# First attention of a two-block kernel: the causal mask applied by products and selections behind the scores, not by matmuls into them

### What is the reference?

```python
def stick_breaking_core(q, k, v):
    ...
    for start in range(0, seq, QBLK):            # QBLK = 128
        end = start + QBLK
        z = jnp.einsum('bhtd,bhsd->bhts', qf[:, :, start:end], kf[:, :, :end]) * scale
        earlier = jnp.arange(end)[None, :] < jnp.arange(start, end)[:, None]
        log_keep = jnp.where(earlier, jax.nn.log_sigmoid(-z), 0.0)
        csum = jnp.cumsum(log_keep, axis=-1)
        log_w = jax.nn.log_sigmoid(z) + (csum[..., -1:] - csum)
        w = jnp.where(earlier, jnp.exp(log_w), 0.0)
        outs.append(jnp.einsum('bhts,bhsd->bhtd', w, vf[:, :, :end]))
```

### Which lines change?

The mask matmuls and their two constants go. The masked blocks of keep are now multiplied by a strict 0/1 mask on VectorE, three products a head, between making keep and splitting it. The weights are cleared on and below the diagonal by GpSimd, three selections a head, behind the exponential; pv waits for the selections of both heads. The order of GpSimd's weight splits in the attention is written out, with the selections of head 0 ahead of the split of unit u + 4 and those of head 1 behind it.

```diff
-            pe.wait_ge(mask_made, 5)
+            pe.wait_ge(mask_made, 2)
 
             def pv(g, bank=1):
 
-                pe.wait_ge(sb_w, 2 * g + 2)
+                pe.wait_ge(sb_cleared, 2 * g + 2)
                 pe.wait_ge(sb_v, g + 1)
...
                         for h in range(2):
-                            pe.matmul(scores(h)[:, o:o + n], k[64 * h:64 * h + 64, i * P:(i + 1) * P],
-                                      q[64 * h:64 * h + 64, SEQ - n:SEQ], start=(part == 0 and i != 3), stop=False,
-                                      skip_group_check=True)
-                for h in range(2):
-                    for o, n in DIAGONALS:
-                        mm = pe.matmul(scores(h)[:, o:o + n], ident_r[:], never[:].rearrange("p a n -> p (a n)")[:, 0:n],
-                                       start=False, stop=False, skip_group_check=True)
-                    mm.then_inc(sb_scored, 1)
+                            mm = pe.matmul(scores(h)[:, o:o + n], k[64 * h:64 * h + 64, i * P:(i + 1) * P],
+                                           q[64 * h:64 * h + 64, SEQ - n:SEQ], start=(part == 0 and i != 3), stop=False,
+                                           skip_group_check=True)
+                            if part == (2 if g else 0) and i == 2:
+                                mm.then_inc(sb_scored, 1)
...
             act.activation(suffix[:], C("suffix"), ACT.Copy).then_inc(mask_made, 1)
             act.activation(every[:], C("all"), ACT.Copy).then_inc(mask_made, 1)
-            act.activation(ident_r[:], ident, ACT.Copy).then_inc(mask_made, 1)
-            act.activation(never[:, 0, :], C("never"), ACT.Copy).then_inc(mask_made, 1)
-            act.activation(never[:, 1, :], C("never"), ACT.Copy).then_inc(mask_made, 1)
...
-            splits(0, UNITS_OF["sb"] + AHEAD)
+            def cleared(g, h):
+
+                pool.wait_ge(sb_w, 2 * g + h + 1)
+                for o, n in DIAGONALS:
+                    m = soft[h][:, o:o + n].rearrange("p (a n) -> p a n", n=P)
+                    ins = pool.affine_select(m, m, pattern=[[0, n // P], [1, P]], compare_op=ALU.is_gt, fill=0.0, base=0,
+                                             channel_multiplier=-1)
+                ins.then_inc(sb_cleared, 1)
+
+            for u in range(4):
+                split_lo(u)
+            for g in range(PAIRS):
+                u, last = PAIR_UNIT[g], g == PAIRS - 1
+                split_lo(u + 2)
+                split_lo(u + 3)
+                cleared(g, 0)
+                if not last:
+                    split_lo(u + 4)
+                cleared(g, 1)
+                for n in range(u + 5, u if last else PAIR_UNIT[g + 1] + 2):
+                    split_lo(n)
...
                     link(dve.scalar_tensor_tensor(out=keep[:], in0=scores(h)[:, 0:SCORES], scalar=0.0, in1=soft[h][:],
                                                   op0=ALU.max, op1=ALU.add))
+                    strict = C("strict")
+                    for o, n in DIAGONALS:
+                        d = keep[:, o:o + n].rearrange("p (a n) -> p a n", n=P)
+                        chain[0] += 1
+                        dve.tensor_tensor(d, d, strict.unsqueeze(1).to_broadcast([P, n // P, P]), ALU.mult).then_inc(link_s, 1)
+                    dve.wait_ge(link_s, chain[0])
                     link(dve.tensor_copy(keep_hi[h][:], keep[:]))
```

More of the change, by code:

```diff
@@ L76 @@
 HB = 64
-CONST_WIDTHS = [("ident", P), ("mean", P), ("heads", P), ("suffix", P), ("all", P), ("never", P), ("strict", P),
+CONST_WIDTHS = [("ident", P), ("mean", P), ("heads", P), ("suffix", P), ("all", P), ("strict", P),
                 ("levels", (len(LEVELS) + 1) * HB), ("scan", SEQ)]
@@ L121, in build_block @@
         every = at("every", [P, P], 24.5, F32R)
-        never = at("never", [P, 2, P], 25, F32R)
-        ident_r = at("ident_r", [P, P], 31, F32R)
         tmp = at("tmp", [P, 2, SEQ], 101.5)
@@ L389, in build_block @@
         sb_w = sem("sb_w")
+        sb_cleared = sem("sb_cleared")
         sb_qk_lo = sem("sb_qk_lo")
@@ L3277, in lay_out @@
         np.eye(P, dtype=f32), np.full((P, P), 1.0 / D, f32), (r // HD_A == c // HD_A).astype(f32),
-        -(r >= c).astype(f32), np.full((P, P), -1.0, f32), (r >= c) * f32(-2.0 ** 100), (r < c).astype(f32),
+        -(r >= c).astype(f32), np.full((P, P), -1.0, f32), (r < c).astype(f32),
         *[((r % HB // b % 2 == 0) & (c[:, :HB] // b == r % HB // b + 1)).astype(f32) for b in LEVELS],
```

### Where does the old version spend its time?

One profiled execution on the slowest core, in us unless ns is written; L12 is line 12 of the kernel. 1 busy time (PEld: TensorE's weight loads), 2 busy tenths in 40 slices (PEclk: granted clock), 3 DMA queues, 4 the chain that ended last, 5 costly groups with the idle time before them and its releaser, 6 DMA issues.

```text
span 1400.2 us, 24701 instructions
## 1 busy us (share of the span) xinstructions
PE 1380.7 (99%) x9656; PEld 1166.3 (83%) x9656; DVE 793.9 (57%) x970; ACT 701.4 (50%) x1215; POOL 798.1 (57%) x599
## 2 busy tenths in 40 slices
PE   8999999999999999999999999999999999999998
PEld 6888888687889888888888987788888888999987
DVE  5566665547646433333544766634459956877732
ACT  6555555436436544444422369555555434444543
POOL 4444444257336666565665465864356864765782
PEclk9999999999999999999999999999999999999999
DMA  5222222132131132322233313210013222333232
GB/s 213 91 89 77 80 86 76 57 108 91 61 121 61 61 106 90 103 91 96 100 105 106 105 62 105 76 33 4 4 61 135 91 90 91 106 101 101 99 106 75
DMA packets 34222, 123.04 MB, mean 88 GB/s; under 512 B 3792, under 2 KB 4304, under 8 KB 34000
## 3 DMA queue, kind: packets, MB, share of 16 engines
q1 hardware_dynamic: 33408, 119.51, 25.4%
q10 hardware_dynamic: 720, 2.20, 0.4%
HBM read 119.59 MB, written 2.10 MB: 87 GB/s over the span
## 4 chain that ended last, share of the span: by engine, by line
PE 86%; DVE 4%; issue 3%; POOL 3%; ACT 2%; DMA 0%; SPq 0%; ACTq 0%; POOLq 0%; DVEq 0%
PE ps L592 16%; PE ps L594 16%; PE ps L593 16%; PE ps L1461 3%; PE ps L1463 3%; PE ps L1462 3%; POOL w_lo L2270 2%; PE ps L1529 1%; PE ps L1530 1%; PE ps L1531 1%; PE ps L714 1%; PE ps L727 1%; PE ps L699 1%; PE ps L966 1%; PE ps L981 1%
## 5 line engine op out<-in xcount | busy, mean ns | idle before, releaser
L2270 POOL TENSOR_TENSOR w_lo<-stage,w_hi 128x512 fp32r<-128x512 f32 x378 | 560.3, 1507 | 390.1 <-ACT w_hi L1560 389.7
L592 PE MATMUL ps<-x_hi,w_lo 128*128 128x512 f32 x712 | 281.1, 395 | 0.0
L594 PE MATMUL ps<-x_hi,w_hi 128*128 128x512 f32 x712 | 277.5, 390 | 0.0
L593 PE MATMUL ps<-x_lo,w_hi 128*128 128x512 f32 x712 | 277.4, 390 | 0.0
L1560 ACT ACTIVATE w_hi<-stage 128x512 fp32r<-128x512 f32 x378 | 216.2, 622 | 60.1 <-DMA stage<-w 45.1
L592 PEld LDWEIGHTS ps<-x_hi,w_lo 128*128 128x128 f32 x712 | 133.7, 188 | 30.7 <-issue 2.6
L594 PEld LDWEIGHTS ps<-x_hi,w_hi 128*128 128x128 f32 x712 | 133.6, 188 | 28.2
L593 PEld LDWEIGHTS ps<-x_lo,w_hi 128*128 128x128 f32 x712 | 133.8, 188 | 27.6 <-issue 1.0
L2782 DVE SCALAR_TENSOR_TENSOR conv<-ps,vcol,conv 128x511 f32<-128x511 f32 x44 | 32.9, 749 | 132.7 <-ACT conv L1780 132.7
L2454 POOL TENSOR_TENSOR w_lo<-stage,w_hi 128x512 fp32r<-128x512 f32 x44 | 75.4, 1744 | 54.0 <-DVE s_val L3148 54.0
L1780 ACT ACTIVATE conv<-ps,vcol 128x512 f32<-128x512 f32 x44 | 34.2, 778 | 121.3 <-PE ps L594 120.3
(11 more groups left out here) (532 smaller groups left out, 3470.0 us busy)
## 6 DMA issues: line engine op xcount, KB each, us to landing
stage<-w SPq DMA_DIRECT2D x211, 512.0 KB, 3.3
extra_stage<-w SPq DMA_DIRECT2D x6, 512.0 KB, 5.0
H<-xT SPq DMA_DIRECT2D x4, 512.0 KB, 7.4
mem<-memT SPq DMA_DIRECT2D x2, 512.0 KB, 10.7
pool_n<-pool_count ACTq DMA_DIRECT2D x1, 1024.0 KB, 5.3
outT<-outs SPq DMA_DIRECT2D x4, 256.0 KB, 2.0
outT<-outs SPq DMA_DIRECT2D x2, 384.0 KB, 2.7
w_small<-small ACTq DMA_DIRECT2D x1, 512.0 KB, 6.3
```

What stands on the lines that cost most here:

```text
L592: pe.matmul(out, wl, hi(k), start=first, stop=False)
L593: pe.matmul(out, wh, lo(k), start=False, stop=False)
L594: mm = pe.matmul(out, wh, hi(k), start=False, stop=end)
L2270: pool.tensor_tensor(unit_lo(b)[:, cols], unit_stage(b)[:, cols], unit_hi(b)[:, cols].bitcast(F32), ALU.subtract).then_inc(wlo_made, 1)
```

### How long did it take before?

| what | value |
|---|---|
| measured time, median of 3 runs | 1402.25 us (1402.21 to 1403.43) |
| span of the profiled execution | 1400.2 us |
| TensorE matmul busy | 1380.7 us (99%) |
| VectorE busy | 793.9 us (57%) |
| ScalarE busy | 701.4 us (50%) |
| GpSimd busy | 798.1 us (57%) |
| TensorE share of the chain that ended last | 86% |
| the 48 mask matmuls, line 719: first and last start | 22.4 and 251.2 us |
| their durations, minimum, median, maximum | 220, 303, 335 ns |
| last product with the values, line 699: start | 271.23 us |

### What happened to the run time?

Change in run time: +1.9%.

| | before | after |
|---|---|---|
| time, median of the runs | 1402.84 us | 1428.83 us (1427.95 to 1429.81) |
| ratio to before, 95% interval | | 1.0187 [1.0172, 1.0201] |
| span of the profiled execution | 1400.2 us | 1427.2 us |
| start of the last product with the values | 271.23 us | 295.54 us |
| from there to the end | 1129.0 us | 1131.7 us |

The account below looks back on a forecast made before the run. The prediction took the ScalarE and VectorE chain, level with TensorE, to bound each pair. 10 us over pairs one to seven, 1 for the seventh's selections and 3.2 for the last pair made 14 us longer: 1416 us, range 1409 to 1423.

Parts of the forecast that it names:

- The chain through ScalarE and VectorE sets the time of a pair: In each pair of heads this chain, level with TensorE, sets the time up to own_sums of head 1, with no slack.
- the term for the masks: Six mask matmuls removed, 0.73 us of TensorE a pair; the chain gets back about half, 0.37 us.
- Three products take about 0.9 us a head: VectorE's three added products on 128 columns, 0.28 us each, make 0.98 us a head, about 0.9 with overlap.
- Head 1 comes 1.4 us later, so a pair grows by 1.4 us: VectorE's products delay head 1 by 1.8 us, less 0.37 for masks: 1.4 us a pair, 10 us over pairs one to seven.
- Whether GpSimd slows VectorE stays open, up to 0.7 us a pair: GpSimd's selections may slow VectorE's splits of head 1, or these may run quieter; either moves the sum up to 0.7 us a pair.
- a quieter time for the cast: VectorE's splits of head 1 might, by their later place, run at a quieter time; up to 0.7 us a pair.
- The selections cost 1 us in the seventh pair and 1.8 us in the last: GpSimd's selections, 1.8 us for three, are covered in most pairs; some 1 us in the seventh, 1.8 us in the last.
- The last pair costs 3.2 us more: In the last pair, selections paid in full at 1.8 us, beside 1.4 us of VectorE.

### Why the prediction had the direction right and the size wrong

The kernel went from 1402.84 to 1428.83 us, 26 us where some 14 us were forecast (1416 us). Each pair of heads passes through a chain of VectorE steps, first head 0 and then head 1; TensorE waits for the results in own_sums and later_sums, the matmuls that add VectorE's sums to the scores. Meanwhile GpSimd makes the low parts of the next weights, its splits.

The main cause of the loss is that VectorE's mask products lengthen this chain, by two parts of nearly the same size in a pair. The first is their own length, 1.74 us for both heads. The second was not forecast: on head 0 they push the two additions behind them into the stretch in which GpSimd splits weights, where these take 1.27 and 1.40 us instead of 0.29 and 0.42, 1.96 us more. TensorE then waits 2.35 us in each of eight pairs for sums that had been in time before in all pairs but the last. The kernel before with the products for head 0 alone took 1424.95 us, 21.4 us more than the 1403.60 us measured beside it, and with those for head 1 alone 1409.63 us, 6.0 us more. With the splits held back until the additions were over, the changed kernel took 1418.26 us.

Point by point:

- **"The chain through ScalarE and VectorE sets the time of a pair": right,** and the term for the masks is near. Six mask matmuls are 0.74 us of TensorE's work in a pair, and the forecast let their removal give back 0.37 us. It gave back 0.5: with the products added and no selections, the pairs at the full clock grew by 2.95 to 2.98 us with the masks kept and by 2.45 us with the masks gone. Both of these kernels took 1429.04 us, as the one without masks lost 1.5 us behind the attention in its profile, the other nothing, and its clock was below full in one pair more.
- **"Three products take about 0.9 us a head": right,** 0.83 us, 0.87 with the gap.
- **"Head 1 comes 1.4 us later, so a pair grows by 1.4 us": wrong, and this is the step that failed.** Pairs grew by 2.5 to 3.2 us; the seventh took 32.08 us from its first weight product to that of the next, for 29.48 before. The forecast took every other operation of the chain at its old length, and it looked only at the need for head 1. It looked past later_sums of head 0, which before had 0.5 us of slack (VectorE ready at 233.51 us, TensorE there at 234.05) and after came 3.0 us later. In the seventh pair, counted from its first weight product, own_sums of head 1 starts 3.26 us later: 0.22 from ScalarE's start, 0.87 and 0.87 from the products, 0.98 and 0.98 from the two additions, 0.69 given back by the cast of head 1, which now meets no split (0.83 us for 1.52), and 0.03 in small terms. The masks give back 0.74 at the next pair. The additions, 1.96 us a pair, are what was left out, some 14 us over the seven pairs that are built like this one, against which the cast gives back some 5 us. Where the splits were held back, pairs grew by 1.5 to 1.6 us, near the 1.4 of the forecast, though the products of head 1 still met splits there. At the first weight product of the last pair the kernel was 18.3 us behind, where 11 were forecast.
- **"Whether GpSimd slows VectorE stays open, up to 0.7 us a pair": named, but put in the wrong place.** It was sought in the splits of head 1 and in the selections. It was in head 0, from the weight splits that were there before, and 1.96 us. The selections held VectorE up by 0.08 us a pair (1.57 us for 1.49 in the low part of head 1). The gain it also allowed for, a quieter time for the cast, came and was 0.69 us.
- **"The selections cost 1 us in the seventh pair and 1.8 us in the last": too much.** Three selections took 0.91 us where GpSimd ran beside an idle VectorE, and about 2.75 us where both ran. The seventh pair did not wait for them; the last waited 0.9 us. Added alone to the kernel before they made 1404.42 us, ratio 1.0005 [0.9996, 1.0015] to the 1403.57 us measured beside it.
- **"The last pair costs 3.2 us more": it cost 6.0.** From its first weight product to the product with the values it took 25.96 us, for 19.99 before. Of the growth, 1.3 us lie ahead of own_sums of head 0, 2.0 us between that and later_sums (VectorE's last two steps of head 0 took 1.52 and 1.76 us beside a split, for 0.49 and 0.82), 2.0 us between that and own_sums of head 1, and 0.8 us ahead of the product with the values, for the selections. Of the third part 1.2 us go to a lower clock of TensorE: VectorE had ended at 289.21 us, and TensorE came to own_sums at 290.40.

The windows of the profile after give the granted clock of TensorE, the third number from the end. Ahead of it stand the length of the window and the busy times of TensorE, its weight loads, VectorE, ScalarE and GpSimd, in us with the number of instructions:

```profile
95.70:131.50 35.80, 33.48 (x194) 28.15 (x192) 22.39 (x26) 18.68 (x25) 17.61 (x17) 0.95 0.23 74
202.00:237.50 35.50, 33.19 (x190) 27.82 (x188) 22.00 (x24) 18.69 (x25) 17.61 (x17) 0.95 0.22 75
284.00:289.00 5.00, 5.00 (x14) 4.13 (x15) 4.90 (x7) 1.24 (x1) 2.41 (x3) 0.50 0.00 0
```

Before, it was 1.00 in every stretch of the attention. In the last one it is 0.50, which is 1.2 GHz of 2.4: it fell behind two waits of TensorE, 2.0 and 2.5 us, and matmuls on 512 columns followed one another in 0.43 us instead of 0.23. In the other two stretches, the third and the sixth pair, it cost 0.6 us each, since those pairs grew by 3.1 and 3.2 us and the rest by 2.5 to 2.6. With the splits held back until the additions were over it was 1.00 throughout.

That VectorE's operations end just behind the split that was running when they began fits what the Trainium skill says in "SBUF — State Buffer", section "Who interferes with whom": a VectorE instruction with two SBUF inputs, against a GpSimd instruction that reads SBUF, or a copy or cast in a two-port mode, shares ports with GpSimd, and the one that comes second is held until the first has finished. The traces agree with it also where it says that nothing is held: VectorE's first step of a head, which adds max(z, 0), has one input in PSUM and one in SBUF, and took 1.49 us beside splits and without them. No run here looks at the port itself, so what is shown is the timing: which operations are slow, and that they are fast again once the splits are moved.

Two things stay open. Some 2.7 us more lie behind the attention in the profile after, which the forecast had at nothing; in the profiles of the other kernels that were run this rest is between -0.3 and 1.5 us more than before, and no cause is shown. And no kernel was run that keeps VectorE clear of GpSimd in both heads, so what the products would cost by their own length alone is not measured.

### What carries over to other kernels?

Where VectorE and GpSimd both work on SBUF, the price of an added VectorE operation is its own length, here 0.87 us a head, and also what the operations behind it come to lie beside, here 1.96 us: look in the timeline for the other engine's next start, here 0.06 us behind an addition, before an operation is put ahead of it. Then check every consumer of the chain, not only the one that is tight already: one with 0.5 us of slack became the longest wait. In this kernel each short VectorE operation that met a split ended only behind that split, four operations beside four splits in a row, so a row of short steps was a costly thing to push into such a stretch.

### What did the runs show of the hardware that was not expected?

- An addition of two SBUF operands on 128x128 took 0.29 us beside an idle GpSimd and 1.27 us beside its splits, one on 128x256 0.42 and 1.40 us, a cast of 128x640 0.49 and 1.47 us: the same 0.98 us more for the three sizes. The three products took 0.83 us alone and up to 2.72 us beside splits.
- GpSimd is slowed as well. A split on 512 columns took 1.27 us alone (two in 2.54 us) and up to 1.60 us beside VectorE after; three selections took 0.91 us alone and 2.75 us beside VectorE.
- Waits of 2.0 to 2.5 us on TensorE were followed by a granted clock below full in the third, the sixth and the last pair after, and not in the other five, though the waits in these were 2.3 us as well. With the splits held back, TensorE waited 2.2 us in each of the first seven pairs and 2.5 us in the last, and the clock stayed at 1.00; with the selections left out it was below full in five of the first seven pairs, behind waits of 2.3 us.
